# The last modulation chunk of three stages hosted one weight chunk earlier, and the second layer's normed x rows written to another buffer

**Trace summary.** One profiled execution on the slowest core, in us unless ns is written; L12 is line 12 of the kernel. 1 busy time (PEld: TensorE's weight loads), 2 busy tenths in 40 slices (PEclk: granted clock), 3 DMA queues, 4 the chain that ended last, 5 costly groups with the idle time before them and its releaser, 6 DMA issues.

```text
span 3679.8 us, 43670 instructions
## 1 busy us (share of the span) xinstructions
PE 3535.9 (96%) x17264; PEld 2851.9 (78%) x17264; DVE 2044.6 (56%) x3212; ACT 1706.0 (46%) x2807; POOL 67.9 (2%) x118
## 2 busy tenths in 40 slices
PE   7899999999999899999999999999999899999998
PEld 1678887888777778878787777866788688888887
DVE  1676754344567757543455544445455567677544
ACT  2333444444422534455645435454445655555443
POOL 1200000000020000000000000000000000000000
PEclk9999999999999999999999999999999999999999
DMA  9654312233365465323365566635656366666665
GB/s 371 202 173 127 102 54 56 60 105 111 109 205 172 154 197 159 92 68 114 108 215 167 160 178 184 181 115 174 187 173 199 101 186 187 185 188 185 196 200 175
DMA packets 351036, 577.32 MB, mean 157 GB/s; under 512 B 25317, under 2 KB 131061, under 8 KB 348913
## 3 DMA queue, kind: packets, MB, share of 16 engines
q1 hardware_dynamic: 344512, 549.47, 48.4%
q0 software_dynamic: 6320, 25.06, 2.2%
HBM read 570.26 MB, written 4.19 MB: 156 GB/s over the span
## 4 chain that ended last, share of the span: by engine, by line
PE 83%; DVE 6%; DMA 5%; ACT 4%; issue 1%; SPq 0%; DVEq 0%; ACTq 0%
PE ps L715 52%; PE ps L1620 14%; PE ps L1296 4%; DMA raw_ring<-in_w_in_dram 3%; PE ps L1208 2%; DVE w_lo L684 2%; ACT w_hi L678 2%; DVE f_arena L802 2%; PE ps L1190 1%; DMA gla_arena<-in_w_ada_dram 1%; PE ps L1181 1%; PE ps L1094 1%; PE ps L1169 1%; PE ps L766 1%; DMA raw_ring<-in_w_out_dram 1%
## 5 line engine op out<-in xcount | busy, mean ns | idle before, releaser
L684 DVE TENSOR_TENSOR w_lo<-raw_ring,w_hi 128x1024 fp32r<-128x1024 f32 (+1 forms) x827 | 1010.0, 1224 | 988.3 <-ACT w_hi L678 986.9
L678 ACT CAST w_hi<-raw_ring 128x1024 fp32r<-128x1024 f32 (+1 forms) x827 | 867.7, 1052 | 1147.5 <-PE ps L715 509.4
L715 PE MATMUL ps<-w_hi,r_a 128*128 128x512 f32 x3552 | 1282.1, 400 | 35.1 <-DVE w_lo L684 18.3
L715 PE MATMUL ps<-w_lo,r_a 128*128 128x512 f32 (+1 forms) x2624 | 1021.6, 389 | 0.0
L715 PE MATMUL ps<-w_hi,r_b 128*128 128x512 f32 (+1 forms) x2272 | 844.4, 391 | 5.4 <-DVE w_lo L684 2.5
L715 PEld LDWEIGHTS ps<-w_hi,r_a 128*128 128x128 f32 x3552 | 671.7, 189 | 198.7 <-issue 33.3
L715 PEld LDWEIGHTS ps<-w_lo,r_a 128*128 128x128 f32 x2624 | 497.4, 190 | 101.9 <-issue 7.9
L715 PEld LDWEIGHTS ps<-w_hi,r_b 128*128 128x128 f32 x2272 | 430.6, 190 | 98.1 <-DVE w_lo L684 4.6
L1620 PE MATMUL ps<-r_a,w_hi 128*128 128x512 f32 x1408 | 492.5, 400 | 0.0
L1620 PE MATMUL ps<-r_a,w_lo 128*128 128x256 f32 x1408 | 381.7, 281 | 0.0
L1620 PEld LDWEIGHTS ps<-r_a,w_hi 128*128 128x128 f32 x1408 | 259.5, 189 | 57.2
(11 more groups left out here) (346 smaller groups left out, 2946.7 us busy)
## 6 DMA issues: line engine op xcount, KB each, us to landing
raw_ring<-in_w_in_dram SPq DMA_DIRECT2D x386, 512.0 KB, 3.7
raw_ring<-in_ffn_w_up_dram SPq DMA_DIRECT2D x176, 512.0 KB, 3.4
raw_ring<-in_w_ada_dram SPq DMA_DIRECT2D x128, 512.0 KB, 3.9
raw_ring<-in_w_out_dram SPq DMA_DIRECT2D x96, 512.0 KB, 3.8
raw_ring<-in_ffn_w_down_dram SPq DMA_DIRECT2D x88, 512.0 KB, 4.7
gla_arena<-in_w_ada_dram SPq DMA_DIRECT2D x64, 512.0 KB, 8.7
raw_ring<-in_w_proj_b_dram SPq DMA_DIRECT2D x32, 512.0 KB, 3.7
raw_ring<-in_w_proj_a_dram SPq DMA_DIRECT2D x16, 512.0 KB, 3.8
```

The source lines that it names most:

```text
L678: nc.scalar.copy(WH[:, ph.s_slot(i, j), 0:n], RAW[:, ph.raw_slot(i, j), 0:n]).then_inc(hi_ready, 1)
L684: nc.vector.tensor_tensor(WL[:, ph.raw_slot(i, j), 0:n], RAW[:, ph.raw_slot(i, j), 0:n], WH[:, ph.s_slot(i, j), 0:n].bitcast(F32), ALU.sub ...
L715: mm = nc.tensor.matmul(PS[:, t, a:z], X(x, k, t), W[w][:, kk * cols + a:kk * cols + z], start=(k == 0 and q == 0), stop=(c == len(js) - 1 ...
```

**Timings so far.**

| what | value |
|---|---|
| median of three executions | 3683.53 us (3681.64 to 3691.14) |
| the profiled execution, its time | 3681.62 us |
| the profiled execution, its span | 3679.8 us |
| TensorE (PE) busy | 3535.9 us, 96% of the span |
| VectorE (DVE) busy | 2044.6 us, 56% |
| ScalarE (ACT) busy | 1706.0 us, 46% |
| mean granted clock of TensorE | 0.986 |
| the chain that ended last | PE 83%, DVE 6%, DMA 5%, ACT 4% |
| spacing of ring issues in win of the second layer, block 2 (four tiles in a chunk) | 5.44 us |
| waits of PE for w_lo, the low parts (L715) | 20.8 us in 14 waits |

**Reference program.**

```python
for l in range(DEPTH):                      # DEPTH = 2
    shift, scale, gate = jnp.split(sc @ w_ada[l] + b_ada[l], 3, axis=-1)        # sc = silu(c)
    shift_c, scale_c, gate_c = jnp.split(scc @ w_ada[l] + b_ada[l], 3, axis=-1) # scc = silu(c_ctx)
    h = rms(x, norm_w[l]) * (1.0 + scale[:, None]) + shift[:, None]
    hc = rms(xc, norm_w[l]) * (1.0 + scale_c) + shift_c
    ... project_stream: u = h @ w_in, split into q, k, v of three attentions and z
    ... three attentions: o_a, o_b, o_c
    x = x + gate[:, None] * merge_out(o_a, o_b, o_c, z, w_out[l])   # (concat(o) * silu(z)) @ w_out
    if not last:
        xc = xc + gate_c * merge_out(oa_c, ob_c, oc_c, z_c, w_out[l])
return x        # then second_block: gated mixer, cross-attention, FFN (not touched here)
```

**Modification.** The eighth modulation chunk of the last block of z and of wout in the first layer, and of block 2 of win in the second layer, is hosted one weight chunk earlier; to make room, one earlier weight chunk hosts two (z block 3 chunk 2, wout block 3 chunk 2, win block 1 chunk 3). The sum and bias that stood behind the stage in wout and win now fall inside its last weight chunk, by the rule that is in the kernel already: pe_with_sum sums in the middle of the chunk's tiles, and mods adds the bias at the head of the chunk. In z both stay where they are. In the second layer ScalarE writes the normed tiles 0 and 1 to XN, the range of the gate rows (GATEB), which nothing reads any more, and waits for the save only afterwards.

```diff
--- before.py
+++ after.py
@@ -176,6 +176,7 @@
         SQK = F[:, E0 + 3584:E0 + 3840].rearrange("p (t n) -> p t n", t=4)
         SQT = F[:, E0 + 3840:E0 + 4096].rearrange("p (b n) -> p b n", b=2)
         ROT = U[:, :, KA:KA + NB]
+        XN = F[:, 8192:12288].rearrange("p (t n) -> p t n", t=2)
         TMP = PBUF
         STQ = F[:, E0 + 6144:E0 + 6656].rearrange("p (t n) -> p t n", t=4)
         STK = F[:, E0 + 6656:E0 + 7168].rearrange("p (t n) -> p t n", t=4)
@@ -264,9 +265,11 @@
         ADAQ = ([(1, b) for b in range(4)] + [(0, b) for b in range(8, 12)] + [(1, b) for b in range(4, 12)])
 
         PLACES = ([("win0", 0, c) for c in range(2, 8)] + [("win0", b, c) for b in range(1, 5) for c in range(8)]
-                  + [("win0", 5, c) for c in range(2)] + [("z0", b, c) for b in range(1, 4) for c in range(8)]
-                  + [("wout0", b, c) for b in range(4) for c in range(8)]
-                  + [("win1", b, c) for b in range(1, 5) for c in range(8)])
+                  + [("win0", 5, c) for c in range(2)] + [("z0", b, c) for b in range(1, 3) for c in range(8)]
+                  + [("z0", 3, c) for c in (0, 1, 2, 2, 3, 4, 5, 6)]
+                  + [("wout0", b, c) for b in range(3) for c in range(8)] + [("wout0", 3, c) for c in (0, 1, 2, 2, 3, 4, 5, 6)]
+                  + [("win1", 1, c) for c in (0, 1, 2, 3, 3, 4, 5, 6, 7)] + [("win1", 2, c) for c in range(7)]
+                  + [("win1", b, c) for b in range(3, 5) for c in range(8)])
         HOSTED, TURN = {}, {}
         assert len(PLACES) == 8 * len(ADAQ)
         for k, p in enumerate(PLACES):
@@ -1136,8 +1139,10 @@
                     pe.wait_ge(act_half, 1)
                     pe.wait_ge(dve_half, 1)
                     pe.wait_ge(tr_free, TRN[f"h{l}"][0])
+                    def x_row(k):
+                        group(TRN[f"h{l}"][0] + k, tr_tiles(lambda t: (XN if t < 2 else X4)[:, t, k * P:k * P + P], 4))
                     for k in range(4):
-                        group(TRN[f"h{l}"][0] + k, tr_tiles(lambda t: X4[:, t, k * P:k * P + P], 4))
+                        x_row(k)
                 for b in range(3):
                     for c in range(8):
                         if b == 0:
@@ -1148,12 +1153,10 @@
                                 pe.wait_ge(act_x, l + 1)
                                 pe.wait_ge(dve_x, l + 1)
                             for k in (2 * c + 4, 2 * c + 5):
-                                group(TRN[f"h{l}"][0] + k, tr_tiles(lambda t: X4[:, t, k * P:k * P + P], 4))
+                                x_row(k)
                         if l == 0 and b == 2:
                             flip(0, c)
 
-                if l:
-                    pe_ada_sum(pe, TURN["win1", 2, 7], ACC["win"])
 
 
                 units, un = ab_units(l), UN[f"a{l}"]
@@ -1340,7 +1343,7 @@
                 def turn_y(k):
                     group(TRN[f"y{l}"][0] + k, tr_tiles(lambda t: U[:, t, ocol(k):ocol(k) + P], T))
                 if l == 0:
-                    pe_ada_sum(pe, TURN["z0", 3, 7], ACC["z"])
+                    pe_ada_sum(pe, TURN["z0", 3, 6], ACC["z"])
                     pe.wait_ge(ada_free, 16)
                     pe.wait_ge(z_used, 4 * T)
                     for k in range(KT):
@@ -1367,7 +1370,6 @@
                                 gate(c)
                             if i == 2:
                                 flip(1, c)
-                    pe_ada_sum(pe, TURN["wout0", 3, 7], ACC["wout"])
                     pe.wait_ge(ada_free, 20)
                 else:
                     for c in range(8):
@@ -1746,12 +1748,12 @@
                 root(f"h{l}", SS[:, 0:4], RINV[:, 0:4])
                 act.wait_ge(rinv_ready, m + 1)
                 if l:
+                    for h in range(2):
+                        cols = slice(D // 2 * h, D // 2 * h + D // 2)
+                        for t in range(2):
+                            ins = nc.scalar.activation(XN[:, t, cols], X4[:, t, cols], ACT.Copy, scale=RINV[:, t:t + 1])
+                        ins.then_inc(act_x if h else act_half, 1)
                     act.wait_ge(x_saved, 64)
-                    for h in range(2):
-                        for t in range(2):
-                            x = X4[:, t, D // 2 * h:D // 2 * h + D // 2]
-                            ins = nc.scalar.activation(x, x, ACT.Copy, scale=RINV[:, t:t + 1])
-                        ins.then_inc(act_x if h else act_half, 1)
                 else:
                     for t in range(2):
                         ins = nc.scalar.activation(X4[:, t], X4[:, t], ACT.Copy, scale=RINV[:, t:t + 1])
@@ -2654,8 +2656,6 @@
                     if c == 7 and b != 2:
                         u_sums(b)
 
-                if l:
-                    dve_ada_bias(dve, TURN["win1", 2, 7])
 
 
                 units, un = ab_units(l), UN[f"a{l}"]
@@ -2835,7 +2835,7 @@
                 dve.wait_ge(o_evac, UN[f"c{l}"] + H_C * T)
                 z_evac(3)
                 if l == 0:
-                    dve_ada_bias(dve, TURN["z0", 3, 7])
+                    dve_ada_bias(dve, TURN["z0", 3, 6])
 
                 def split_y(ks):
                     split(f"y{l}", ks, lambda x, k: XT1[x][:, k, 0:T * P], T * P)
@@ -2906,8 +2906,6 @@
                     if c == 1 and b:
                         for t in range(T):
                             w_added(b - 1, t)
-                if l == 0:
-                    dve_ada_bias(dve, TURN["wout0", 3, 7])
 
             def first_block(name, ph, scale):
```

**Forecast.** The prediction took TensorE to bound the kernel, 3535.9 of 3679.8 us busy. Its terms, -1.4 - 2.2 + 1.6 + 2.0 + 1.3 = +1.3 us, gave 3685 us, range 3677 to 3692.

**Effect.** Change in run time: +0.68%.

| | before | after |
|---|---|---|
| median | 3683.77 us (3681.64 to 3691.14) | 3712.95 us (3706.53 to 3718.06) |
| ratio of after to before | | 1.0068, 95% interval 1.0056 to 1.0080 |
| span of the profiled execution | 3679.8 us | 3704.7 us |
| PE busy | 3535.9 us | 3543.2 us |
| mean granted clock | 0.986 | 0.983 |

A forecast was written before the change was run, and what follows sets the result against it.

The forecast's parts named there:

- none in the slower z stage: First layer's z stage: the extra transfer of the doubled chunk was to cost no stall there.
- The output stage: First layer's wout: +2.0 us of stalls behind the doubled chunk, +1.6 us on the norm from the bias ahead of gating.
- The end of z: End of the first layer's z stage: VectorE's last two modulation operations move to an earlier step, -1.4 us.
- The second layer: End of block 2: TensorE's wait for the bias goes, -2.2 us; stalls behind the doubled chunk, +1.3 us.
- The new place for the normed x: Start of the second layer: ScalarE no longer held by the save's 1.89 us, but VectorE's chain releases the first matmul; gain about 0.

**Why the prediction missed.**

The prediction was 3685 us and no change that shows; the kernel took 3712.95 us, ratio 1.0068 (1.0056 to 1.0080), 25 us more by the ratio. It had given 0.05 to a kernel slower by over 0.3%.

**The step that failed: "none in the slower z stage".** The prediction saw that an extra w_ada chunk in the five-buffer ring makes the next two weight chunks' transfers start one TensorE chunk later. It priced that as the latency of a chunk against the time between two chunks on TensorE, and put the z stage at nothing, with the one word "slower" as its reason (in the kernel before, the issues of two weight chunks of this block lie 7.5 to 12.3 us apart). The runs show the opposite: this stage paid the most, 17.3 us net in its last block. In z the weight chunks lie between the units of an attention, and the cast and the subtraction of chunk c + 2 stand in the queues of ScalarE and VectorE at the steps of chunk c, ahead of the softmax of the next unit. With the doubled chunk in the ring, chunk 3 takes the buffer that TensorE frees by ending chunk 1. At the steps of chunk 1 both engines thus stand still until TensorE has ended that very chunk and the transfer that this releases has landed, and their lead over TensorE is gone. The late chunk does not hold up its own product, which is far off, but the softmax behind it in the same queues, and that is what TensorE needs next. TensorE finished a weight chunk at 950.84 us, and the transfer that it released ran from 950.85 to 954.76, the cast and the subtraction to 957, VectorE's scaling and maximum to 960.9, the exponential to 961.7: a wait of 10.1 us, and 7.7 us one chunk later. In the kernel before, the same transfer left 9 us earlier, together with the w_ada chunk ahead of it. The Trainium skill says that the queues of ScalarE, VectorE and GpSimd "are strict FIFO" (PSUM — Partial Sum Buffer, section Engine vs sequencer instructions). The trace agrees: ScalarE ran nothing for 10.04 us ahead of the cast at 954.76, and its exponential came after it.

**The main cause is the order of the ring in z block 3, the last block of z in the first layer, and it is shown.** One more unused transfer at that place in the kernel before, with no more modulation work, took 3702.74 us against 3684.93 us (ratio 1.0055, 1.0038 to 1.0072) and brought both waits of TensorE for the exponential back, 9.8 and 7.3 us. The modulation work of that chunk done twice, with the ring untouched, took 3686.86 us (ratio 1.0010) and brought no wait for it over 1.7 us. The whole change with only z put back took 3691.42 us (ratio 1.0020): 18 of the 25 us go with it. The stretch of this block took 84.6 to 86.2 us in the four profiled executions that have the added or moved transfer, and 67.1 to 68.6 us in the four that have not.

**A second price that the prediction left out is the clock.** The granted clock was 1.00 up to the first wait, 0.67 and 0.68 in the windows of the two waits (951 to 962 and 972 to 981 us), and 0.85 and 0.88 in the 10 and 19 us behind them; over the stretch it was 0.88 against 1.00, a mean of its two levels of 1.2 and 2.4 GHz, and TensorE was busy 65.3 us instead of 61.1 us. Of the 17.3 us that this stretch grew, 4.3 us are this, and 13.0 us are idle time. In the run with the one unused transfer it was much the same: 0.87, and TensorE busy 65.9 us. The Trainium skill describes such a gate, which drops the clock towards 1.2 GHz after waits and lets the next matmuls run slow (TensorE: Matmul & The Clock Gate, section HAM oscillation — how this bites in real kernels). The trace agrees with it: TensorE was busy without a break from 962 to 972 us, right behind the first wait, at a granted clock of 0.85.

**The output stage was right in mechanism and too small.** Predicted for the last block of wout in the first layer were 2.0 us of stalls behind the doubled chunk and 1.6 us on the norm. Measured were waits of 1.37 and 3.55 us for w_lo, the low parts of a weight chunk, 4.9 us together, then 2.3 us more of TensorE's busy time beside the sum, which the prediction did not count. The second wait has the reason given: VectorE had 5.83 us of modulation in a row ahead of the subtraction. The norm came 1.3 us later than these alone would make it: the sum of 1.84 us now lies inside the last chunk, of which 0.6 us come back in a shorter tail, since the norm is ready 4.3 us after TensorE's last product instead of 4.8 us. Together the stretch grew by 8.5 us, from 49.2 to 57.6, where 3.6 were forecast. With only this part put back, a profiled execution took 47.6 us for it, and three others with this part as before 47.3 to 47.5; the two others that have it changed took 56.1 and 56.4. So 8.5 us is rather low than high. With the bias moved behind the gating of the first two tiles, the norm came 1.2 us sooner after the sum.

**The end of z was right.** From TensorE's last value product to the first turn of y it took 8.44 us before and 6.77 us after: 1.7 us gained, 1.4 forecast. This gain is lost in the 19 us that the stage pays ahead of it.

**The second layer gained nothing; -0.9 us was forecast.** The wait of 2.21 us for the bias went, but TensorE then waited 0.88 us in the same place for ScalarE's evacuation of the block, and 0.91 us behind the doubled chunk, for which 1.3 us had been booked (the latency of 5.95 us against 5.44 us between chunks leaves 0.5 us for each of two chunks, not 0.6). TensorE's busy time from the layer's first product to the turn that had waited for the bias was 120.1 us at a granted clock of 0.97, against 118.3 us at 0.99; how much of that the change makes stays open, since this stretch took 120.7 to 121.6 us in three traces with the old order and 121.2 to 122.1 in five with the new one. The second layer's part alone measured 3686.54 us, ratio 1.0002 (0.9993 to 1.0011).

**The new place for the normed x gained 0, as forecast.** ScalarE starts at once and TensorE turns 1.6 us sooner after the reciprocal (2.5 against 4.15 us), but VectorE's chain (norm of tiles 2 and 3, tables, two weight subtractions, two splits) takes 10.0 us to the first product in the kernel before, in the kernel after and in every other run. TensorE only stands idle longer behind the turns, 3.85 instead of 2.21 us, until r_b, the low parts of the rows, is there. These numbers are from the run that had the second layer's part alone.

The rest of the program, from the turn of qa on, took 3.3 us less in the profiled execution after than before. What that is stays open: the profiled executions of kernels that do not differ there vary by some us too (with only the second layer's part left, the first layer's z stage, which is the same code, ended 8.3 us later than in the kernel before, and 7.9 us of that were there at 728 us already).

**What to carry to other kernels.**

A transfer added to a ring of fixed order can cost much more than its own time, because it moves later transfers to the release of another buffer. Before adding one, write down for each of the next chunks which buffer it takes, who frees it and when, and then look at what stands behind that chunk in the queues of the engines that prepare it: the wait is paid by the first thing TensorE needs from those queues. In wout that was the late chunk itself, and two waits came to 4.9 us; in z it was the softmax behind it, and two waits came to 17.8 us. That the chunks of a stage are slow does not make it a safe place. And a fix for a wait of 2 us at the end of a stage should be held against the waits that it can make in its middle.

**What the runs showed of the hardware.**

- After a wait of 10.1 us of TensorE that ended at 961.8 us, the stretch 962 to 972 us ran at a granted clock of 0.85; after one of 7.7 us, the stretch 981 to 1000 us ran at 0.88. The kernel before had 1.00 from 941 to 1008 us. The rows of the two stretches, PEclk again ahead of the DMA share:

```profile
962.00:972.00 10.00, 10.00 (x50) 8.73 (x49) 3.91 (x8) 1.05 (x3) 0.00 (x0) 0.85 0.19 53
981.00:1000.00 19.00, 18.91 (x82) 14.77 (x82) 11.36 (x19) 4.98 (x8) 0.00 (x0) 0.88 0.38 113
```

- The same code ran at different granted clocks in the profiled executions of kernels that do not differ there: in the last block of wout as it was before, TensorE was busy 44.6 us in four of them (granted clock 0.98 to 1.00) and 46.2 us in one (0.94). A difference of 2 us between two single traces of such a stretch should not be put down to a change until other traces repeat it.
